# Attention scores with 64 rows of contraction: even and odd heads issued in turn into two PSUM banks that are open at once

## The chip, the core and the metric

One core of a Trainium2 chip runs the whole program. The metric is the device time of one execution in microseconds (us), taken as the median of several runs. TensorE does the matrix products and appears in the profile as PE (its weight loads apart, as PEld); VectorE is DVE, ScalarE is ACT, GpSimd is POOL, and SP is the engine that issues most of the DMAs.

## What is computed

Two transformer blocks one after the other on 256 tokens of width 1024, all in float32. Each block has attention and a mixture of experts. The change touches three sets of scores, all with heads of 64 values:

```python
# first block: an index that picks keys, then attention over the picked keys
rel = jax.nn.relu(jnp.einsum('bthd,bsd->bths', qib, ki).astype(jnp.float32))        # 8 heads of 64
s = jnp.einsum('bthd,btkhd->bthk', qb, ks).astype(jnp.float32) * (Dh ** -0.5)       # 8 heads of 64
# second block: neighbourhood attention
s = jnp.einsum('bhrqd,bhrjkd->bhrqjk', qg, kb).astype(jnp.float32) * (Dh ** -0.5)   # 8 heads of 64
```

The first block works in query blocks of 128 tokens, and the first of them sees 128 keys, the second 256. The neighbourhood attention has 256 keys for either half of the queries. Two more attentions are in the program and keep their code path: one over a memory (4 heads of 128) and one with 8 heads of 96.

## The kernel before

Every engine has its own instruction list, written out by hand in one order, and the engines meet at semaphores. TensorE's list goes through the program in stages: projections of the input (`linear`, L754: 128 query rows at a time, k tiles of 128), transposes (`turn`, L765), scores, turned probabilities, outputs (L798), and so on. Then come the experts: loops (`quads`, L879 to L954) that stream their weights from memory, and in the second block a loop over full tiles (L931 and L943) ahead of that.

PSUM is a ring of banks of 512 float32 columns, seven in the first block and eight in the second (`BANKS`). `plan_groups` lists every use of a bank in program order, with the engine that empties it. `opened(key)` takes the next bank of the list and waits until the group seven (or eight) places earlier has been read; `closed(mm)` lets the last product of the group raise `bank_filled`, for which the reader waits. ACT empties the index scores (relu, L1247), DVE the attention scores (scale and mask, L1628, then a maximum over each head, L1630); ACT then does the exponentials (L1290).

The operands of a 64-row head lie in pairs: head h is on partitions 0 to 63 where h is even and 64 to 127 where it is odd (`pair`, `pair_keys`). So an even head's product uses the upper 64 rows of the array and an odd head's the lower 64. Every float32 product shows up in the trace as two passes, each a LDWEIGHTS and a MATMUL: one `nc.tensor.matmul` counts as x2.

`score_heads` says which heads share a bank: 512 columns hold four heads of 128 keys or two of 256. Before the change it lists all even heads, then all odd ones: for 256 keys the banks hold [0, 2], [4, 6], [1, 3], [5, 7], and for 128 keys [0, 2, 4, 6], [1, 3, 5, 7]. TensorE fills one bank after the other. Below, a **run** is a row of passes on one half of the rows: 8 passes, then 8 on the other half. The four stretches are the index scores of query block 0 (`index_scores(0)`, 16 passes of 128 columns) and 1 (16 of 256), the first block's attention scores (`scores("dsa", ...)`, 16 of 128 and at once 16 of 256), and the neighbourhood scores (`scores("na", ...)`, 32 of 256). DVE, ACT and SP have work of their own beside each of them.

Of the kernel before, what the change touches and what calls it, by code (L numbers as in the profile page):

```python
# [29 lines left out]
HEADS = 8  # L30
# [192 lines left out]
def build_program(nc, A, out, dbg=None):  # L223
# [3 lines left out]
    for seg, listed in enumerate(groups):  # L227
        seen = {"act": sum(r == "act" for g in groups[:seg] for _, r in g),
                "dve": sum(r == "dve" for g in groups[:seg] for _, r in g)}
        base = sum(len(g) for g in groups[:seg])  # L230
        for n, (key, reader) in enumerate(listed):
            seen[reader] += 1
            group_at[key] = (seg, n, base + n + 1, reader, seen[reader])
# [8 lines left out]
    with ctx:  # L242
        def sb(name, shape, dt=F32):
            return ctx.enter_context(nc.sbuf_tensor(name, shape, dt))[:]
# [3 lines left out]
        def E(name):  # L248
            if name not in sems:
                sems[name] = ctx.enter_context(nc.semaphore(name))  # L250
            return sems[name]
# [8 lines left out]
        qiT = sb("qiT", [P, 4, S])  # L260
        kiT = sb("kiT", [P, S])
# [49 lines left out]
        tri, iota, tok_id, order = lists[:, 0:P], lists[:, P:2 * P], lists[:, 2 * P:2 * P + 2], lists[:, 2 * P + 2:]  # L311
# [60 lines left out]
        def slot_of(job):  # L372
            seg, j, (_, _, _, n, k) = job_at[job]
            s = j % SLOTS
            return ring[:, 2 * s:2 * s + 2, :].rearrange("p a n -> p (a n)")[:, 0:k * n]\
                .rearrange("p (k n) -> p k n", k=k)
# [353 lines left out]
        def _(pe):  # L730
            made = [0]

            def opened(key):

                seg, n, value, reader, _ = group_at[key]
                assert value == made[0] + 1, key
                if n >= BANKS[seg]:
                    _, _, _, before, count = group_at[groups[seg][n - BANKS[seg]][0]]
                    pe.wait_ge(E(f"bank_read_{before}"), count)
                return bank[:, n % BANKS[seg], :]  # L740

            def closed(ins):
                made[0] += 1
                ins.then_inc(E("bank_filled"), 1)

            def linear(key, job, lhs, t, c0=0, n=None):
                b = opened(key)
                _, _, (_, _, _, width, nk) = job_at[job]
                n = n or width
                w = slot_of(job)  # L750
                s, v = loaded_value(job)
                pe.wait_ge(E(f"weights_loaded{s}"), v)
                for k in range(nk):
                    mm = nc.tensor.matmul(b[:, 0:n], lhs(k, t), w[:, k, c0:c0 + n], start=(k == 0), stop=(k == nk - 1))  # L754
                closed(mm)

            def tok(src):
                return lambda k, t: src[:, k, t * P:(t + 1) * P]

            def turn(key, pieces, rows_=P):  # L760

                b = opened(key)
                for j, piece in enumerate(pieces):
                    m = piece.shape[-1]
                    tr = nc.tensor.transpose(b[0:m, j * P:(j + 1) * P], piece, ident[:])  # L765
                closed(tr)
# [8 lines left out]
                    turn_half_x(name, src, ready, before + t + 1, t)  # L775

            def scores(name, t, q, k, heads, nk, paired):
                for i, hs in enumerate(score_heads(heads, nk, paired)):
                    b = opened(f"{name}.s.{t}.{i}")
                    for j, h in enumerate(hs):  # L780
                        mm = nc.tensor.matmul(b[:, j * nk:(j + 1) * nk], q(h, t), k(h, nk), start=True, stop=True)  # L781
                    closed(mm)

            def prob_pieces(heads, nk):
                return [(h, kt) for h in range(heads) for kt in range(nk // P)]
# [20 lines left out]
            def pair(src):  # L806
                return lambda h, t: src[64 * (h % 2):64 * (h % 2) + 64, h // 2, t * P:(t + 1) * P]
# [156 lines left out]
            b = opened("cols")  # L964
# [39 lines left out]

            def index_scores(t):
                nk = (t + 1) * P
                for i, hs in enumerate(score_heads(HEADS, nk, True)):
                    b = opened(f"idx.{2 * t + i}")
                    for j, h in enumerate(hs):
                        half = 64 * (h % 2)  # L1010
                        mm = nc.tensor.matmul(b[:, j * nk:(j + 1) * nk], pair(qiT)(h, t), kiT[half:half + 64, 0:nk], start=True, stop=True)
                    closed(mm)

            def both_columns(name, jobs_, lhs, t, c0):
                for n in range(2):
# [15 lines left out]
            turn("kiT", [ki_twice[:, t, :] for t in range(2)])  # L1031
            copied(pe, "kiT")
            index_scores(0)
            z_columns(3, 0)
            index_scores(1)
            z_columns(3, 1)
            turn_x("memT", mem, "rows_ready", ready_value("memn") - 2)
# [6 lines left out]
            for g2 in range(2):  # L1044
                b = opened(f"mixT.{g2}")
                for j in range(2):
                    g = 2 * g2 + j
                    for k in range(2):
                        mm = nc.tensor.matmul(b[:, j * S:(j + 1) * S], Z[:, k, U0 + g * P:U0 + (g + 1) * P], poolm[:, g, k, :],
                                              start=(k == 0), stop=(k == 1))  # L1050
                closed(mm)
            copied(pe, "mixT.1")
            for g2 in range(2):
                b = opened(f"ypT.{g2}")
                for j in range(2):
                    g = 2 * g2 + j
                    mm = nc.tensor.matmul(b[:, j * S:(j + 1) * S], poolw[:, g, :], mixT[:, g, :], start=True, stop=True)
# [6 lines left out]
            for t in range(2):  # L1064
                scores("dsa", t, pair(qT), pair_keys(kT), HEADS, (t + 1) * P, True)
# [32 lines left out]
            for t in range(2):  # L1098
                scores("mem", t, lambda h, t: qT[:, h, t * P:(t + 1) * P], lambda h, nk: kmT[:, h, 0:nk], XH, S, False)
# [17 lines left out]
            for t in range(2):  # L1117
                turn_half_x("xT3", tmp, "xn_ready", 5 + t, t)
                copied(pe, f"xT3.{2 * t + 1}")
                b = opened(f"route1.{t}")  # L1120
                for k in range(KD):
                    mm = nc.tensor.matmul(b[:, 0:36], tok(hT)(k, t), rw1[:, k, :], start=(k == 0), stop=(k == KD - 1))
# [31 lines left out]
            for t in range(2):  # L1154
                scores("na", t, pair(qT), pair_keys(kT), HEADS, S, True)
# [76 lines left out]
        def _(act):  # L1232
# [116 lines left out]
            def index_scores(t):  # L1349
                nk = (t + 1) * P  # L1350
                for i, hs in enumerate(score_heads(HEADS, nk, True)):
                    copy(f"idx.{2 * t + i}", relu[t][:, hs[0]:hs[-1] + 1:2, 0:nk], lambda b: flat(b, len(hs), nk), ACT.Relu)
# [956 lines left out]
def score_heads(heads, nk, paired):  # L2309

    per = 512 // nk
    order = [h for parity in range(2) for h in range(parity, heads, 2)] if paired else list(range(heads))
    return [order[i:i + per] for i in range(0, heads, per)]


INPUTS = ['x', 'mem', 'mix_norm', 'w_in', 'pool_w', 'pool_scale', 'q_norm', 'k_norm', 'idx_k_norm', 'w_out',
# [41 lines left out]
```

## Time and profile before

| | |
|---|---|
| time, median of 3 runs | 1280.31 us (1280.3 to 1280.59) |
| the profiled execution: time | 1279.15 us |
| the profiled execution: span from first to last instruction | 1277.3 us |
| mean granted TensorE clock | 0.92 of 2.4 GHz |
| PE, DVE, ACT, POOL busy | 81%, 30%, 16%, 7% of the span |
| share of the chain that ended last | PE 64%, DMA 25%, DVE 6%, ACT 2% |

The time lies 1.85 us above the span, for what is around the first and the last instruction. A granted clock of 1.00 is 2.4 GHz, 0.50 is 1.2 GHz. Two passes of MATMUL may be in flight at the same time, so PE's busy time counts the union, and the mean duration of one is longer than the distance from one to the next.

### The profile page before, as it was taken

The numbers are of one execution on the slowest core, as the hardware profiler recorded it, in microseconds if no ns is written. First come the engines' busy times: TensorE is split into PE (matmuls) and PEld (weight loads), VectorE is DVE, ScalarE is ACT, GpSimd is POOL, SyncE is SP. The second block draws the span as 40 slices with busy tenths as digits, with TensorE's granted clock in tenths as the row PEclk, the third lists the DMA queues.
The fourth block names the chain that finished last, engine by engine and source line by source line (L and its number), as shares of the span: only waits on it lengthen the run. The fifth ranks groups of instructions, "written<-read, shape, count | busy, mean of one in ns | idle before, by whom it ended". The sixth has DMA issues, their size and how long they took to land.

```text
span 1277.3 us, 14078 instructions
## 1 busy us (share of the span) xinstructions
PE 1040.8 (81%) x5251; PEld 579.2 (45%) x5251; DVE 377.8 (30%) x872; ACT 210.3 (16%) x449; POOL 86.1 (7%) x144
## 2 busy tenths in 40 slices
PE   6999998866665666589999997899999999644554
PEld 3545533432221112144665544588788778211111
DVE  1694213143000000144723125522222222333113
ACT  2214202220100000021623112111111111000000
POOL 3000011101000000000000000101110110122000
PEclk9999998987888887889999997899999999887887
DMA  8551568873999999952488859789999997999993
GB/s 287 199 198 66 198 236 316 320 311 145 419 421 421 422 421 421 425 135 68 187 292 331 328 195 359 304 335 361 356 350 356 362 350 269 407 417 419 420 422 145
DMA packets 71144, 395.73 MB, mean 310 GB/s; under 512 B 16924, under 2 KB 19240, under 8 KB 39176
## 3 DMA queue, kind: packets, MB, share of 16 engines
q1 hardware_dynamic: 56056, 329.58, 66.1%
q0 software_dynamic: 11888, 54.19, 11.7%
q10 hardware_dynamic: 3168, 11.54, 2.2%
q8 instruction: 19, 0.31, 0.1%
q14 instruction: 13, 0.11, 0.0%
HBM read 347.05 MB, written 49.19 MB: 310 GB/s over the span
## 4 chain that ended last, share of the span: by engine, by line
PE 64%; DMA 25%; DVE 6%; ACT 2%; issue 2%; SPq 1%; DVEq 0%; ACTq 0%; POOLq 0%; POOL 0%
PE bank L754 27%; DMA wring<-in_w_pack 23%; PE bank L943 12%; PE bank L954 6%; PE bank L895 3%; PE bank L912 3%; PE bank L765 3%; PE bank L798 2%; PE bank L983 2%; PE bank L781 2%; SPq L469 1%; DMA wring<-in_pack_z.0 1%; DMA PR<-xn_dram,token_now 1%; PE bank L887 1%; DVE PT L1973 1%
## 5 line engine op out<-in xcount | busy, mean ns | idle before, releaser
L754 PE MATMUL bank<-wring,hT 128*128 128x512 f32 (+3 forms) x608 | 251.7, 575 | 8.5 <-DVEq L1521 3.8
L895 PE MATMUL bank<-wring,kT 128*32 128x512 f32 x832 | 126.8, 767 | 93.7 <-DMA wring<-in_w_pack 89.4
L754 PEld LDWEIGHTS bank<-wring,hT 128*128 128x128 f32 x608 | 114.6, 200 | 136.4 <-issue 127.6
L943 PEld LDWEIGHTS bank<-qT,wring 128*128 128x128 f32 x1408 | 162.2, 194 | 13.2 <-issue 13.2
L943 PE MATMUL bank<-qT,wring 128*128 128x128 f32 x1408 | 162.5, 277 | 2.8 <-DVE qT L1963 2.8
L895 PEld LDWEIGHTS bank<-wring,kT 128*32 128x32 f32 x832 | 30.1, 136 | 187.4 <-DMA wring<-in_w_pack 108.1
L954 PE MATMUL bank<-wring,PT 128*128 128x512 f32 x176 | 81.4, 606 | 1.3
L912 PE MATMUL bank<-wring,kiT 128*32 128x512 f32 x416 | 58.3, 710 | 17.7 <-DMA wring<-in_w_pack 15.8
L754 PE MATMUL bank<-wring,yT 128*128 128x512 f32 x160 | 71.1, 598 | 1.6 <-issue 0.9
L1973 DVE TENSOR_TENSOR PT<-bank,PT 128x256 f32<-128x256 f32 x22 | 9.3, 424 | 191.8 <-ACT PT L1324 191.8
L1963 DVE TENSOR_SCALAR qT<-bank,gs,modc 128x128 f32<-128x128 f32 x184 | 60.7, 402 | 3.0 <-PE bank L931 2.2
L1937 DVE TENSOR_TENSOR PT<-bank,PT 128x256 f32<-128x256 f32 x13 | 5.5, 425 | 188.3 <-ACT PT L1333 188.3
L919 PE MATMUL bank<-yT 128*128 128x512 f32 x104 | 48.1, 606 | 15.6 <-ACT yT L1338 15.6
L1247 ACT ACTIVATE wring<-bank 128x512 f32<-128x512 f32 (+3 forms) x40 | 21.9, 562 | 171.7 <-PE bank L754 169.7
L954 PEld LDWEIGHTS bank<-wring,PT 128*128 128x128 f32 x176 | 31.7, 190 | 38.1 <-issue 31.5
L1333 ACT ACTIVATE PT<-bank 128x256 f32<-128x256 f32 x13 | 5.0, 384 | 264.0 <-PE bank L895 264.0
L754 PEld LDWEIGHTS bank<-wring,yT 128*128 128x128 f32 x160 | 29.7, 190 | 41.0 <-issue 39.2
L653 POOL COPY token_now<-token_list 128x1 uint32 (+1 forms) x23 | 4.6, 202 | 521.2 <-DVEq L1521 313.6
L919 PEld LDWEIGHTS bank<-yT 128*128 128x128 f32 x104 | 18.7, 190 | 46.1 <-ACT yT L1338 27.5
L1315 ACT ACTIVATE PR<-bank 128x512 f32<-128x512 f32 x44 | 23.9, 594 | 94.5 <-PE bank L954 94.5
L912 PEld LDWEIGHTS bank<-wring,kiT 128*32 128x32 f32 x416 | 15.9, 127 | 51.3 <-issue 42.5
L1290 ACT ACTIVATE PR<-PR,st 128x256 f32<-128x256 f32 (+1 forms) x56 | 26.8, 481 | 34.8 <-DVEq L1521 34.8
(357 smaller groups left out, 976.9 us busy)
## 6 DMA issues: line engine op xcount, KB each, us to landing
wring<-in_w_pack SPq DMA_DIRECT2D x178, 1024.0 KB, 19.8
wring<-in_w_pack SPq DMA_DIRECT2D x22, 2048.0 KB, 9.5
y_dram<-gateB SPq DMA_DIRECT2D x8, 4096.0 KB, 19.5
wring<-in_w_ada POOLq DMA_DIRECT2D x24, 1024.0 KB, 7.0
y_dram<-PR ACTq DMA_DIRECT2D x22, 512.0 KB, 9.3
wring<-in_pack_z.0 SPq DMA_DIRECT2D x1, 2048.0 KB, 12.4
wring<-in_pack_z.2 SPq DMA_DIRECT2D x1, 2048.0 KB, 20.4
wring<-in_pack_z.3 SPq DMA_DIRECT2D x1, 2048.0 KB, 8.7
```

Of the source, the lines that this page charges most:

```text
L754: mm = nc.tensor.matmul(b[:, 0:n], lhs(k, t), w[:, k, c0:c0 + n], start=(k == 0), stop=(k == nk - 1))
L765: tr = nc.tensor.transpose(b[0:m, j * P:(j + 1) * P], piece, ident[:])
L781: mm = nc.tensor.matmul(b[:, j * nk:(j + 1) * nk], q(h, t), k(h, nk), start=True, stop=True)
L798: mm = nc.tensor.matmul(b[:, h * dv:(h + 1) * dv], PT[:, n, :], v(h, kt), start=(kt == 0), stop=(kt == nk // P - 1))
L895: mm = nc.tensor.matmul(bank[lane[j], 0, :], xqT[:, k, lane[j]], quad_w[:, g, j, (k % 4) * 512:(k % 4 + 1) * 512], start=(k == 0), stop=(k ...
L912: mm = nc.tensor.matmul(bank[lane[j], 2 + half, :], hidqT[:, f, lane[j]], quad_w[:, 2, j, f * D + half * 512:f * D + (half + 1) * 512], st ...
L919: mm = nc.tensor.matmul(bank[:, 4 + 2 * t + half, :], mix[:, t * P:(t + 1) * P], ysq[:, half, :], start=False, stop=False, skip_group_chec ...
L943: mm = nc.tensor.matmul(bank[:, 2, f * P:(f + 1) * P], item_gate_up(s)[:, k, f * P:(f + 1) * P], xT[:, s, k, :], start=(k == 0), stop=(k = ...
L954: mm = nc.tensor.matmul(bank[:, half, :], hidT[:, s, f, :], item_down(s)[:, f, half * 512:(half + 1) * 512], start=(f == 0), stop=(f == 1))
L983: mm = nc.tensor.matmul(bank[lane[j], 7, :], silc[:, k:k + 1].broadcast_to([P, SLAB]), w[:, 512 * j:512 * (j + 1)], start=(k == 0), stop=F ...
L1290: ins = nc.scalar.activation(PR[:, t, h, 0:nk], PR[:, t, h, 0:nk], ACT.Exp, bias=st[:, 400 + 8 * t + h:401 + 8 * t + h], accum_out=st[:, 4 ...
L1963: ins = V.tensor_scalar(xT[:, slot, k, :], bank[:, 6 + k // 4, (k % 4) * P:(k % 4 + 1) * P], gain[:, k:k + 1], shift[:, k:k + 1], ALU.mult ...
```

## The change

`score_heads` pairs the banks: for 256 keys the list is now [0, 2], [1, 3], [4, 6], [5, 7]; for 128 keys it stays. Where heads are paired, TensorE opens two banks, for the even and the odd list, and issues one product into each in turn; both are closed after the last pair. `opened` takes an argument for the second bank, whose number in the list is one ahead. The readers (ACT and DVE) walk the same new list, one bank after the other as before.

```diff
-            def opened(key):
+            def opened(key, ahead=0):
 
                 seg, n, value, reader, _ = group_at[key]
-                assert value == made[0] + 1, key
+                assert value == made[0] + 1 + ahead, key
...
             def scores(name, t, q, k, heads, nk, paired):
-                for i, hs in enumerate(score_heads(heads, nk, paired)):
+                listed = score_heads(heads, nk, paired)
+                if paired:
+                    for i in range(0, len(listed), 2):
+                        halves_of_rows(f"{name}.s.{t}", i, listed, q, k, t, nk)
+                    return
+                for i, hs in enumerate(listed):
...
+            def halves_of_rows(name, i, listed, q, k, t, nk):
+
+                even, odd = opened(f"{name}.{i}"), opened(f"{name}.{i + 1}", 1)
+                for j, (h0, h1) in enumerate(zip(listed[i], listed[i + 1])):
+                    first = nc.tensor.matmul(even[:, j * nk:(j + 1) * nk], q(h0, t), k(h0, nk), start=True, stop=True)
+                    second = nc.tensor.matmul(odd[:, j * nk:(j + 1) * nk], q(h1, t), k(h1, nk), start=True, stop=True)
+                closed(first)
+                closed(second)
...
 def score_heads(heads, nk, paired):
 
     per = 512 // nk
-    order = [h for parity in range(2) for h in range(parity, heads, 2)] if paired else list(range(heads))
-    return [order[i:i + per] for i in range(0, heads, per)]
+    if paired:
+        return [list(range(2 * i + parity, 2 * (i + per), 2)) for i in range(0, heads // 2, per) for parity in range(2)]
+    return [list(range(i, i + per)) for i in range(0, heads, per)]
```

`index_scores` has the same loop written out, with `idx.{2 * t + i}` and `idx.{2 * t + i + 1}` as its banks.

How TensorE's list changes is seen at two places. The first is TensorE's list from the end of the first projection of chunk 3 to the second one, with the index scores of query block 1 in between; kiT and qiT are the turned index keys and queries, and what a row waits for stands in brackets. Before:

```order
L754 MATMUL bank<-wring,hT 128x512 x7
L1011 MATMUL bank<-kiT,qiT 128x256 [waits bank_read_act]
L1011 MATMUL bank<-kiT,qiT 128x256
L1011 MATMUL bank<-kiT,qiT 128x256 [waits bank_read_act]
L1011 MATMUL bank<-kiT,qiT 128x256
L754 MATMUL bank<-wring,hT 128x512 [waits weights_loaded0,bank_read_act]
```

The second and third rows are the bank of heads 0 and 2, the next two an odd bank; the two banks between them, [4, 6] and [1, 3], read the same and are left out. With the change, where L1029 is the even head and L1030 the odd one:

```order
L754 MATMUL bank<-wring,hT 128x512 x7
L1029 MATMUL bank<-kiT,qiT 128x256 [waits bank_read_act]
L1030 MATMUL bank<-kiT,qiT 128x256
L1029 MATMUL bank<-kiT,qiT 128x256
L1030 MATMUL bank<-kiT,qiT 128x256
L754 MATMUL bank<-wring,hT 128x512 [waits weights_loaded0,bank_read_act]
```

The four middle rows are now two banks at once, filled in turn; the same four stand there a second time. The waits for free banks come once for each pair, ahead of its first product. The second place is TensorE's list at the attention scores of the first block, behind the turned keys (L765); here DVE had emptied some of the ring's banks. Before:

```order
L765 MATMUL bank<-ident,wring 128x128 x3
L781 MATMUL bank<-kT,qT 128x128 [waits bank_read_act]
L781 MATMUL bank<-kT,qT 128x128 x3
L781 MATMUL bank<-kT,qT 128x128 [waits bank_read_dve]
L781 MATMUL bank<-kT,qT 128x128 x3
L781 MATMUL bank<-kT,qT 128x256 [waits bank_read_dve]
L781 MATMUL bank<-kT,qT 128x256
L781 MATMUL bank<-kT,qT 128x256 [waits bank_read_act]
```

With the change (of the alternating rows the first of each are shown):

```order
L765 MATMUL bank<-ident,wring 128x128 x3
L793 MATMUL bank<-kT,qT 128x128 [waits bank_read_dve,bank_read_act]
L794 MATMUL bank<-kT,qT 128x128
L793 MATMUL bank<-kT,qT 128x128
...
L793 MATMUL bank<-kT,qT 128x256 [waits bank_read_act,bank_read_dve]
L794 MATMUL bank<-kT,qT 128x256
L793 MATMUL bank<-kT,qT 128x256
```

The wait for DVE, which stood ahead of the fifth product, now stands ahead of the first. The neighbourhood scores change as the 256-column ones here do, and no other engine's list has another operation or another length.

## Rows read from the trace of the kernel before

**Rows 1.** The page: its head, and the chain that ended last, by engine.

```profile
span 1277.3 us, 14078 instructions
PE 64%; DMA 25%; DVE 6%; ACT 2%; issue 2%; SPq 1%; DVEq 0%; ACTq 0%; POOLq 0%; POOL 0%
```

**Rows 2.** The chain that ended last: start us, us, what.

```profile
61.59 2.90 PE bank L1011 x16
...
71.55 1.75 PE bank L765 x16
73.30 27.47 PE bank L754 x64
...
110.47 4.07 PE bank L781 x30
...
606.65 4.91 PE bank L781 x32
611.57 15.66 PE bank L754 x40
627.22 1.75 PE bank L765 x16
...
676.47 6.91 PE bank L781 x32
```

**Rows 3.** PE's timeline at the four stretches: start us, us, engine, line, operation.

```profile
52.82 1.71 PE L1011 MATMUL bank<-kiT,qiT 64*128 64x128 f32 x16 [0.94 <-ACT kiT L1247]
54.46 0.70 PE L754 MATMUL bank<-wring,hT 128*128 128x512 f32 x1
...
61.52 2.97 PE L1011 MATMUL bank<-kiT,qiT 64*128 64x256 f32 x16
64.42 0.70 PE L754 MATMUL bank<-wring,hT 128*128 128x512 f32 x1
...
110.47 4.07 PE L781 MATMUL bank<-kT,qT 64*128 64x128 f32 x32 [0.84 <-ACT kT L1247]
114.47 0.70 PE L754 MATMUL bank<-wring,gateB 128*128 128x512 f32 x1
...
606.65 4.91 PE L781 MATMUL bank<-kT,qT 64*128 64x256 f32 x32 [1.07 <-ACT kT L1247]
611.49 0.59 PE L754 MATMUL bank<-wring,qiT 128*128 128x384 f32 x1
```

**Rows 4.** L781 in stretches: length, PE busy (xMATMULs in flight there), granted clock, DMA.

```profile
606.65:607.60 0.95, 0.95 (x4) 1.00 1.09 466
607.60:611.49 3.89, 3.89 (x29) 1.00 0.55 232
...
607.50:607.60 0.10, 0.10 (x2) 1.00 0.76 328
607.64:607.70 0.06, 0.06 (x3) 1.00 0.64 273
```

**Rows 5.** Timelines of DVE and ACT beside and behind the scores.

```profile
107.91 0.69 DVE L2078 TENSOR_TENSOR yT<-bank,cols 128x512 f32<-128x512 f32 x1 [0.17 <-PE bank L1057]
...
607.89 2.67 DVE L1628 SCALAR_TENSOR_TENSOR PR<-bank,wring 128x512 f32<-128x512 f32 x4 [5.72 <-PE bank L781]
...
613.04 2.48 DVE L1628 SCALAR_TENSOR_TENSOR PR<-bank,wring 128x512 f32<-128x512 f32 x4
...
616.94 1.59 ACT L1247 ACTIVATE wring<-bank 128x384 f32<-128x384 f32 x4
```

**Rows 6.** Waits from 92 to 115 us: who waited for whom, us in total, times, longest.

```profile
DVE yT L2078 <- PE bank L1057: 6.5, 2, 6.3
```

**Rows 7.** Waits of POOL (205 to 260 us), and the chain's longest DMA piece there.

```profile
POOL wring L642 <- PE bank L983: 33.3, 11, 9.8
```

```profile
222.41 6.96 DMA wring<-in_w_ada
```

More of the change, by code:

```diff
@@ L1006, in index_scores, with key_half @@
                 nk = (t + 1) * P
[L1007 to L1012, printed above, removed]
+                listed = score_heads(HEADS, nk, True)
+                def key_half(h, n):
+                    return kiT[64 * (h % 2):64 * (h % 2) + 64, 0:n]
+                for i in range(0, len(listed), 2):
+                    even, odd = opened(f"idx.{2 * t + i}"), opened(f"idx.{2 * t + i + 1}", 1)
+                    for j, (h0, h1) in enumerate(zip(listed[i], listed[i + 1])):
+                        first = nc.tensor.matmul(even[:, j * nk:(j + 1) * nk], pair(qiT)(h0, t), key_half(h0, nk), start=True, stop=True)
+                        second = nc.tensor.matmul(odd[:, j * nk:(j + 1) * nk], pair(qiT)(h1, t), key_half(h1, nk), start=True, stop=True)
+                    closed(first)
+                    closed(second)
             def both_columns(name, jobs_, lhs, t, c0):
```

## The prediction, made before the changed kernel ran

> **What bounds the kernel now.** I read the page's head and chain first: the profiled span is 1277.3 us, and PE holds 64% of the chain that ended last, DMA 25% [rows 1]. A change on PE pays only where PE is the chain. So the second view was the chain in order of time. It runs through the score stretches themselves (x30 or x32 on L781, x16 on L1011) and through the PE work right behind them: 27.47 us of projections after the index scores, 15.66 us after the neighbourhood scores, without a piece of another engine in between [rows 2]. The reader should see there that nothing but TensorE decides when these stages end.
>
> The third view is PE's timeline, which gives what each stretch costs from its first pass to the first pass of what follows [rows 3]: index block 0, 54.46 - 52.82 = 1.64 us; index block 1, 64.42 - 61.52 = 2.90; attention of block one, 114.47 - 110.47 = 4.00; neighbourhood, 611.49 - 606.65 = 4.84. Together 13.38 us, 1% of the time. The neighbourhood stretch ran at a granted clock of 1.00 [rows 4], that is 2.4 GHz.
>
> The fourth observation decides the size. Passes that cannot overlap have a known pace: the 96-row scores, 256 columns too, take 6.91 / 32 = 0.216 us a pass, and 128-column transposes 1.75 / 16 = 0.109 [rows 2]. At 0.216 the 32 neighbourhood passes would last 6.91 us, but they last 4.84. So even and odd heads overlap already, in part. How far follows from two stretches with the same columns. Let r be the distance from the start of one run of eight passes to the start of the next, and c the entry and exit cost. Then 2.90 = r + 8 x 0.216 + c and 4.84 = 3r + 8 x 0.216 + c, hence r = 0.97 and c = 0.20. A run alone would take 8 x 0.216 = 1.73. So the next run starts 0.97 us in, with about half of its predecessor still to do. The slices agree: in the first 0.95 us only 4 passes are in flight at all, and in the next 3.89 us 29 are; just before 607.60 two are in flight (one running, one draining), just after 607.64 three [rows 4]. For 128 columns, 1.64 = r' + 8 x 0.109 + c gives r' = 0.57. Check on the stretch not used yet: attention, 2 x 0.57 + 0.97 + 1.73 + 0.20 = 4.04 against 4.00 measured.
>
> My reading: the two halves of the array are independent streams, each at 0.216 (or 0.109) us a pass. TensorE can look past waiting passes, but only about four. With runs of eight, the other half stands idle for the first half of each run.
>
> **The change, part by part.** It removes no pass and adds none. Runs become two passes long (one float32 product), within the four that TensorE was seen to look past. Then both streams are fed all the time, and a stretch lasts half its passes at the lone pace, plus c, plus the delay d with which the second stream starts:
> - index block 0: 8 x 0.109 + 0.20 = 1.07 + d, saves 0.57 - d;
> - index block 1: 8 x 0.216 + 0.20 = 1.93 + d, saves 0.97 - d;
> - attention: 0.87 + 1.73 + 0.20 = 2.80 + d, saves 1.20 - d;
> - neighbourhood: 16 x 0.216 + 0.20 = 3.66 + d, saves 1.18 - d.
>
> The sum is 3.92 - 4d. No row shows d, so I bound it. From below: 0, since a third pass is in flight within 0.04 us of the place where the first run falls to four waiting [rows 4]. From above: the second stream starts only when both passes of the first product are through, 2 x 0.109 = 0.22 us where the stretch starts with 128 columns, 0.43 with 256, 1.30 in all; then the saving is 2.6. I take d = 0.1, near the lower end, since the start at the run boundary is the nearest row there is. The saving is 3.92 - 0.4 = 3.5 us.
>
> **Added waits.** The pair opens both banks ahead of its first product. In attention that is a wait for DVE's reading of ypT.0 in front of the first product, not the fifth, and for ypT.1 in front of the third bank. Behind such a wait all of PE would stand, and DVE behind PE. But DVE's last such reading starts at 107.91 and takes 0.69 [rows 5], so it is over at 108.6, and the stretch starts at 110.47, held by ACT's copies of the keys. In the other stretches the banks were emptied by copies for which PE has waited anyway. Price 0; it would be at most 0.69 if that cover were gone.
>
> **The readers.** The even stream keeps its pace, so the first bank closes at the same instant after the start as now; the others close earlier. DVE's first neighbourhood reading stays at 607.89 and its four take 2.67 us [rows 5]: it was and stays behind PE. Its chain of readings and maxima does not get shorter, and does not hold PE. What stands behind PE's next products: the first banks of the projections that follow (uq) need the first DVE readings, done one by one from 608.6, while PE would come to them at 611.49 - 1.1 = 610.4. Four banks later (ukv) PE comes at 616.6 - 1.1 = 615.5 (sixteen passes of 384 columns, an estimate of 0.32 each from 27.47 / 64 = 0.43 for 512, after 611.49), and the DVE reading that it needs starts at 613.04 and takes a quarter of 2.48 [rows 5]. Next y.4.0 needs ACT's first copy after 616.94, done by 617.4; its own sixteen passes of 0.43 end at 627.2, so PE comes to it at 620.3 - 1.1 = 619.2. The turned probabilities start at 627.22, now 626.1, and need ACT's exponentials, over at 616.94 [rows 2, 5]. The smallest cover is 1.8 us; none is used up.
>
> **Does the saving reach the end?** In the first block, the saving at the index (1.3 us) meets DVE's preparation of q and k. DVE waited 6.3 us for PE after it [rows 6], so it isn't late. Then the chain has DMA pieces, such as 6.96 us for the adaptive weights at 222.41. Those are asked for when TensorE frees a buffer: POOL waited 33.3 us, 11 times, for exactly that [rows 7]. They move with PE. I count all four savings to the end.
>
> **A rule against it.** The slices show passes of a later run starting while passes ahead of them wait: 29 in 3.89 us, where one stream could start 18 [rows 4]. The Trainium skill, in "TensorE: Matmul & The Clock Gate", Part 3, holds that matmuls start and end strictly in program order, without reordering. By that rule, the present neighbourhood scores could overlap only at the three run boundaries, one pass each: (32 - 3) x 0.216 + 0.20 = 6.5 us, against 4.84 measured. The trace does not agree with it.
>
> **The sum.** The profiled execution took 1279.15 us (span 1277.3 and 1.85 around it); minus 3.5 it would be 1275.7. The median of the runs stands 1.16 above the profiled one, so I forecast 1280.31 - 3.5 = 1276.8. Anything under 0.2%, 2.6 us, counts as no change.
>
> **Rivals.**
> 1. Starts in program order. Alternation still overlaps: the second pass of an even product with the first of the odd one, and so on. Then d is one pass, 0.11 or 0.22, 0.65 in all, and the time is 1280.31 - 3.27 = 1277.0. This is what the skill's rule above would give. Against it stands the 4.84. Chance 0.1; it lies within the forecast's own range.
> 2. Part of it is lost: two streams of 128 columns ask for a pass each 0.055 us, and none of the rows shows that kept up. If issue caps them at the present average, (1.64 - 0.20) / 16 = 0.09, index block 0 gains nothing and attention only 4.00 - (1.44 + 1.73 + 0.20) = 0.63. The gain is 0.97 + 0.63 + 1.18 - 3 x 0.1 = 2.5 us, 1277.8. The 256-column stretches ask for one each 0.108 us, the pace of ordinary 128-column work. Chance 0.14.
> 3. A wait takes the place: a DMA or DVE step that I take to move with PE does not, and block one's 2.5 us end there, leaving the neighbourhood's 1.1: 1279.2. For it: DMA holds a quarter of the chain. Against it: the rows on POOL's waits. Chance 0.08.
> 4. Slower: the overlap is lost. What TensorE does now is to switch halves after eight passes; if a change of halves at every product made it finish one before it starts the other, every pass would cost its lone pace: 1.94 + 3.66 + 5.4 + 7.1 = 18.1 against 13.4 us, 4.7 more, 1285.0. The point from which it decides: with 48 products, a price above 3.5 / 48 = 0.07 us per switch makes it a loss. For it: no row shows an order with short runs. Against it: in the overlapped slices passes of both halves alternate in execution without a gap. Chance 0.06.
>
> **How the numbers follow.** The forecast with rival 1 has 0.72 (gain 2.6 to 3.9; with 0.5 us for the spread between executions, 1275.9 to 1278.2). Range for 8 in 10: 1275.8 to 1279.0, which takes in rival 2 and some of rival 3. Faster by over 0.2%: 0.72 and 0.04 of rival 2, whose time lies at that bound, 0.76. Slower: rival 4, 0.06. The same: the rest, 0.18.
>
> **What the new profile would show.** Neighbourhood scores of about 3.8 us up to the next projection, attention 2.9, index 1.2 and 2.0; from the second pass on three or more in flight; DVE's first reading still 1.24 us after the stretch's start; the projections behind at their old lengths, and the turned probabilities without a wait. The forecast is wrong if the stretches stay at 4.84 and 4.00 (no more overlap), or if they shrink and a DMA piece further on grows by as much.

## The result, and the profile of the changed kernel

The changed kernel took 1273.81 us in the median (15 runs, 1270.85 to 1281.68), the kernel before 1280.59 beside it (15 runs, 1278.4 to 1285.05): ratio 0.9958, 95% interval 0.9943 to 0.9974. Three more measurements of it gave 0.9955, 0.9965 and 0.9949. The mean of the four is 5.5 us faster, more than the 3.5 forecast, and the median lies 2.0 us below the range's lower end. Part of these 2.0 us belongs to this sample: by its ratio the time would be 1280.31 x 0.9958 = 1274.9, 0.9 below the range, and the three later medians (1274.83, 1275.61, 1274.91) are 0.2 to 1.0 below it.

The page of the profiled execution (1270.85 us, the fastest of the fifteen), beside [rows 1]:

```profile
span 1269.0 us, 14085 instructions
PE 64%; DMA 25%; DVE 6%; ACT 2%; issue 2%; SPq 1%; DVEq 0%; ACTq 0%; POOLq 0%; POOL 0%
```

The four stretches on PE's timeline, beside [rows 3] (start us, us, engine, line, operation; L793 and L1029 are even heads, L794 and L1030 odd ones):

```profile
51.49 0.37 PE L1029 MATMUL bank<-kiT,qiT 64*128 64x128 f32 x1 [0.94 <-ACT kiT L1267]
51.50 0.37 PE L1030 MATMUL bank<-kiT,qiT 64*128 64x128 f32 x1
...
52.58 2.41 PE L754 MATMUL bank<-wring,hT 128*128 128x512 f32 x5
...
59.65 0.48 PE L1029 MATMUL bank<-kiT,qiT 64*128 64x256 f32 x1
...
61.58 1.98 PE L754 MATMUL bank<-wring,hT 128*128 128x512 f32 x4
...
107.62 0.37 PE L793 MATMUL bank<-kT,qT 64*128 64x128 f32 x1 [0.85 <-ACT kT L1267]
...
110.44 2.84 PE L754 MATMUL bank<-wring,gateB 128*128 128x512 f32 x6
...
601.61 0.48 PE L793 MATMUL bank<-kT,qT 64*128 64x256 f32 x1 [1.07 <-ACT kT L1267]
601.61 0.48 PE L794 MATMUL bank<-kT,qT 64*128 64x256 f32 x1
...
605.26 5.43 PE L754 MATMUL bank<-wring,qiT 128*128 128x384 f32 x16
```

From the first pass to the next operation: 52.58 - 51.49 = 1.09 us (before 1.64), 61.58 - 59.65 = 1.93 (2.90), 110.44 - 107.62 = 2.82 (4.00), 605.26 - 601.61 = 3.65 (4.84). The sum is 9.49 against 13.38: 3.9 us saved. The odd stream starts 0.00 to 0.01 us behind the even one, and each goes on at 0.11 us a pass of 128 columns and 0.216 of 256.

DVE's first reading comes 602.85 - 601.61 = 1.24 us after the start, as in [rows 5], and behind the scores nothing waits: the two chain pieces there are as long as in [rows 2].

```profile
602.85 2.48 DVE L1648 SCALAR_TENSOR_TENSOR PR<-bank,wring 128x512 f32<-128x512 f32 x4 [5.72 <-PE bank L794]
```

```profile
70.46 27.47 PE bank L754 x64
...
605.33 15.66 PE bank L754 x40
620.99 1.75 PE bank L765 x16
...
670.24 6.91 PE bank L786 x32
```

From the start of the neighbourhood scores to the next block of unpaired scores it is 670.24 - 601.61 = 68.63 us, and was 676.47 - 606.65 = 69.82: 1.19 us less, exactly the stretch. So the saving is carried. More appears 165 us behind the start of the neighbourhood scores, in the projections and transposes ahead of block two's expert loop. In the chain of the kernel before:

```profile
772.14 2.56 PE bank L754 x16
774.70 1.72 PE bank L765 x8
...
777.92 11.68 PE bank L754 x32
```

and of the changed one:

```profile
765.90 2.00 PE bank L754 x16
767.90 0.89 PE bank L765 x8
...
770.30 10.62 PE bank L754 x32
```

The same passes take 2.56 + 1.72 + 11.68 = 15.96 us before and 2.00 + 0.89 + 10.62 = 13.51 after. Slices of 2 us around the stage's start show why (length, PE busy, granted clock, DMA share, GB/s). Before:

```profile
770.14:772.14 2.00, 0.00 (x1) 1.00 0.97 391
772.14:774.14 2.00, 2.00 (x15) 0.81 1.03 426
774.14:776.14 2.00, 2.00 (x11) 0.50 1.04 424
...
782.14:784.14 2.00, 2.00 (x4) 0.63 0.99 408
```

After:

```profile
763.90:765.90 2.00, 0.00 (x0) 1.00 0.93 375
765.90:767.90 2.00, 2.00 (x18) 1.00 1.02 420
...
769.90:771.90 2.00, 1.60 (x14) 1.00 1.03 424
771.90:773.90 2.00, 2.00 (x6) 0.50 1.07 438
773.90:775.90 2.00, 2.00 (x4) 0.64 1.00 414
```

Before, TensorE spends 2 x (0.38 + 4 x 1 + 0.74) = 10.2 us at 1.2 GHz (each term is how far a slice's clock lies from 1.00 towards 0.50; four slices of before are at 0.50, three of them left out here), after 2 x (1 + 0.72) = 3.4. In both TensorE stood idle in the slice ahead of the stage, with its clock still at 1.00. The passes are the same and the engine was as idle ahead of them; what has changed is the place in the stage at which the clock falls, and for how long.

The profiled pair differs by 8.3 us. 3.9 are the stretches and 2.45 this stage; 1.3 (52.82 - 51.49) is there before the first changed instruction and is no effect of the change. The last 0.65 us lie in places where two executions of one kernel differ as well: between 211 and 306 us (from 207 in the changed kernel), for one, this profile took 93.52 us against 94.62, and the other three of the changed kernel 96.11, 96.61 and 96.85.

### The profile page after: what moved, and what is told of

Read it like the earlier page. It is cut to its first block, busy times and chain, and to the rows that moved or that the text cites. A ratio compares the mean times of both kernels' runs of the same rounds, so it can differ in the third digit from the quotient of the medians.

```text
span 1269.0 us, 14085 instructions
## 1 busy us (share of the span) xinstructions
PE 1035.0 (82%) x5251; PEld 572.8 (45%) x5251; DVE 377.8 (30%) x872; ACT 210.2 (17%) x449; POOL 86.2 (7%) x144
## 4 chain that ended last, share of the span: by engine, by line
PE 64%; DMA 25%; DVE 6%; ACT 2%; issue 2%; SPq 1%; DVEq 0%; ACTq 0%; POOLq 0%; POOL 0%
PE bank L754 27%; DMA wring<-in_w_pack 23%; PE bank L957 13%; PE bank L968 6%; PE bank L926 3%; PE bank L909 3%; PE bank L765 3%; PE bank L812 2%; PE bank L997 2%; SPq L469 1%; DMA wring<-in_pack_z.0 1%; DMA PR<-xn_dram,token_now 1%; PE bank L786 1%; PE bank L901 1%; DVE PT L1993 1%
```

## The experiments

All were timed against the kernel before on the same chip, in one to five rounds. Two theories stood after the result. **Streams and carriage**: the stretches save 3.9 us, all of which reaches the end, and the rest is scatter between executions. **Streams and clock**: the stretches also shift where TensorE is granted half its clock, and this gives more. The rivals of the prediction were still to be told apart as well.

### The same two kernels again

No edit: each kernel a second time (and below a third, a fourth), under a new label.

> The kernel before, unchanged, against itself. Theory A (the change is worth what its four stretches lose, 3.9 us, and what was measured beyond that is the granted clock, which differs from execution to execution): ratio 1.000, but single executions 3 to 6 us apart, the slower ones at a lower mean granted clock; with time against clock on one line. Theory B (the change gives more than the stretches, through a wait or a clock window further on): executions of one kernel lie close together, within 1 us as the first three did, and the clock does not sort them.

> The changed kernel again. Both theories: index scores, attention scores and neighbourhood scores as in its first profile, 1.0, 1.9, 2.8 and 3.65 us. Theory A: at the same mean granted clock it lies 3.9 us under the kernel before, ratio near 0.997. Theory B: ratio 0.995 or lower, 6 us or more, also at the same clock.

Measured: 1281.39 against 1280.54, ratio 1.0004 (0.9993 to 1.0015), and 1274.83, ratio 0.9955 (0.9938 to 0.9972). The stretches and the stage came out again as above: 15.97 us of PE pieces in the first, 13.51 in the second. So the lengths come back in a second profile of either kernel. The time of the changed kernel again lies further down than the first theory has it (ratio near 0.997).

### Short runs, without alternation

```diff
 def score_heads(heads, nk, paired):
 
     per = 512 // nk
-    order = [h for parity in range(2) for h in range(parity, heads, 2)] if paired else list(range(heads))
-    return [order[i:i + per] for i in range(0, heads, per)]
+    if paired:
+        return [list(range(2 * i + parity, 2 * (i + per), 2)) for i in range(0, heads // 2, per) for parity in range(2)]
+    return [list(range(i, i + per)) for i in range(0, heads, per)]
```

This is the whole edit, made to the kernel before: the new list of heads, but one bank filled after the other, in the index scores too. That gives runs of four passes at 256 columns and, as before, of eight at 128.

> The banks in the new order ([0, 2], [1, 3], [4, 6], [5, 7]), but filled one after the other, so runs of 4 passes for 256 columns; 128 columns stay as before, with runs of 8. If TensorE starts a pass of the other half past up to three waiting ones, a run of four hides nothing: index block 1 falls from 2.90 to 1.95 us, the neighbourhood scores from 4.84 to 3.7, attention from 4.00 to 3.4, index block 0 stays at 1.64. Gain at the same clock 2.7 us, ratio 0.998. If what counts is that both banks are open at once and products alternate (rival), these stretches stay at 2.90, 4.84 and 4.00 and the ratio at 1.000.

Measured: 1275.16, ratio 0.9954 (0.9937 to 0.9971), 5.9 us faster where 2.7 were expected. Its profiled execution was the slowest of the seven (1280.39 us, mean clock 0.907), so mainly the stretches are read from it. They are 1.64, 2.03, 3.36 and 3.75 us, 10.78 in all, 2.6 less than before.

```profile
51.87 1.71 PE L1011 MATMUL bank<-kiT,qiT 64*128 64x128 f32 x16 [0.93 <-ACT kiT L1247]
...
60.58 2.10 PE L1011 MATMUL bank<-kiT,qiT 64*128 64x256 f32 x16
...
605.38 3.83 PE L781 MATMUL bank<-kT,qT 64*128 64x256 f32 x32 [1.07 <-ACT kT L1247]
609.13 1.24 PE L754 MATMUL bank<-wring,qiT 128*128 128x384 f32 x3
```

Runs of four overlap almost fully at 256 columns: 3.75 is only 0.10 us, half a pass, more than 3.65, where runs of eight cost 1.19 more. That agrees with the reading of TensorE as looking past about four waiting passes; at 128 columns no run has runs of four. Two open banks are needed only where a bank holds four heads, at 128 columns (1.64 against 1.09).

The whole time is another matter. This kernel saves 2.6 us in the scores and was as fast as the change, which saves 3.9. The 3.3 us between 2.6 and 5.9 are the largest gap of any kernel here, and its one profile, of an execution 5.2 us above its median, doesn't show where the median run wins them.

### The change with its saving filled up again

```diff
                     second = nc.tensor.matmul(odd[:, j * nk:(j + 1) * nk], q(h1, t), k(h1, nk), start=True, stop=True)
+                if t == 1 and i == len(listed) - 2:
+                    for _ in range(3):
+                        second = nc.tensor.matmul(odd[:, j * nk:(j + 1) * nk], q(h1, t), k(h1, nk), start=True, stop=True)
```

The last odd product of each stretch is made three times more (in `index_scores` 3 - t times), into the same columns. Order and banks of the change stay; its time goes back in.

> The changed kernel with 11 odd products repeated into the same columns at the ends of the four stretches: 3 of 128 columns, 2, 3 and 3 of 256 columns, at 0.22 and 0.43 us each 4.1 us of TensorE in all. Theory A (only the length of the stretches counts): back to the time before at the same clock, ratio 1.000. Theory B (the gain beyond 3.9 us comes from somewhere else in the change): it stays 2 to 3 us under the kernel before, ratio 0.998.

Measured: 1282.16, ratio 1.0013 (1.0001 to 1.0026). The stretches are 1.76, 2.79, 4.11 and 4.95 us, 13.61 in all against 13.38, and the stage is back at 15.96. So the gain goes with the lengths: the order of the readers and the two banks held open bring none by themselves. If anything the kernel is slower, 1.7 us (0.1 to 3.3) for 0.2 us of longer stretches.

### One block alone

```diff
-                listed = score_heads(heads, nk, paired)
-                if paired:
+                turns = name not in ['dsa']
+                listed = score_heads(heads, nk, paired, turns)
+                if paired and turns:
...
+    if paired and not turns:
+        order = [h for parity in range(2) for h in range(parity, heads, 2)]
+        return [order[i:i + per] for i in range(0, heads, per)]
```

The first kernel has the change in the neighbourhood scores alone (its index scores are as before too), the second, with `'na'` in place of `'dsa'`, in the first block alone. The readers walk the matching lists.

> Alternation in the neighbourhood scores alone; index and attention scores of block one as before. Both theories: that stretch 3.65 us instead of 4.84, nothing else of the stretches. Step theory (the gain there shifts where TensorE's clock falls to half behind it, in the stage from the last output projection of block two to its expert loop; the two profiles of the changed kernel have 8.8 us at half clock there, three profiles with the old length 13.5): the two stretches of that stage take 4.4 and 11.15 us instead of 5.8 and 12.2, and the whole gains 3.4 to 3.6 us, ratio 0.9973. Proportional theory (chance in the clock): 1.2 us, ratio 0.9991, and that stage as often long as short.

> Alternation in the index and attention scores of block one alone; the neighbourhood scores as before, 4.84 us. Step theory: the stage ahead of block two's expert loop stays at 5.8 and 12.2 us, the gain is that of the three stretches, 2.7 us less 0 to 1 us that the waits ahead of block one's expert loop take back, ratio 0.998 to 0.9985. Proportional theory of a gain half as large again everywhere: 4 us, ratio 0.9969.

Measured: 1277.46 against 1281.08, ratio 0.9978 (0.9962 to 0.9994), 2.8 us; and 1279.04, ratio 0.9984 (0.9972 to 0.9995), 2.0 us. By the stretches alone it should be 1.2 and 2.7. The order is the other way round, but each figure lies inside its interval (0.8 to 4.9, and 0.6 to 3.6), so the times alone settle nothing. Both profiles show a second place with two forms, the last pass over weights of block one's expert loop and the 128 passes of projections that follow. The chain of the neighbourhood-only kernel there, the projections of the kernel before, and the chain of the first-block-only kernel:

```profile
531.05 3.67 PE bank L927 x32
...
548.75 52.79 PE bank L754 x128
```

```profile
549.79 53.41 PE bank L754 x128
```

```profile
530.07 3.67 PE bank L927 x32
...
769.53 3.10 PE bank L754 x16
772.63 1.72 PE bank L765 x8
775.86 12.81 PE bank L754 x32
```

The same 32 passes take 3.67 us or 5.37, and the 128 behind them 52.8 or 53.4, 2.3 us less together in the quick form. Their windows in the kernel before and in the last of the three (length, busy time of PE, PEld, DVE, ACT, POOL, then granted clock, DMA share, GB/s) show the clock, 0.68 against 1.00:

```profile
530.40:535.77 5.37, 5.34 (x32) 1.56 (x32) 0.00 (x0) 0.00 (x0) 0.00 (x0) 0.68 0.98 418
```

```profile
530.07:533.74 3.67, 3.64 (x32) 1.10 (x32) 0.00 (x0) 0.00 (x0) 0.00 (x0) 1.00 1.01 429
```

The later stage takes 2.05 + 1.72 + 12.22 = 15.99 us in the neighbourhood-only kernel, against the forecast of the step theory, which had its gain there. In the first-block-only kernel it has a third form, 3.10 + 1.72 + 12.81 = 17.63 us. The time changes in steps at such places: 13.5, 16.0 or 17.6 us here.

### The saving given back in small parts

```diff
                     second = nc.tensor.matmul(odd[:, j * nk:(j + 1) * nk], q(h1, t), k(h1, nk), start=True, stop=True)
+                if name == "na.s.1" and i == len(listed) - 2:
+                    for _ in range(1):
+                        second = nc.tensor.matmul(odd[:, j * nk:(j + 1) * nk], q(h1, t), k(h1, nk), start=True, stop=True)
```

One added product, then two, at 0.43 us each.

> The changed kernel with one odd product (two passes, 0.43 us) repeated at the end of the neighbourhood scores: that stretch 4.08 us. Step theory: the stage ahead of the expert loop gives it back in part or takes more, but not 0.43 with certainty; still nearer the short lengths (4.4 and 11.15), ratio 0.9955 to 0.996. Proportional theory: 0.43 us slower than the changed kernel, and the stage unchanged.

> The same with two odd products, 0.86 us: that stretch 4.52 us, two thirds of the way back to 4.84. Step theory: the stage flips to its long form somewhere between 0.43 and 1.29 us of filling, and with it 2.4 us are lost at once: ratio either 0.9958 or 0.998. Proportional theory: 0.86 us slower than the changed kernel, ratio 0.9962.

Measured: 1278.43 against 1281.08, ratio 0.998 (0.9966 to 0.9994), and 1276.34, ratio 0.9967 (0.9954 to 0.998). The neighbourhood stretch lasts 4.09 and 4.52 us, as filled in. In both profiles, with 0.44 or 0.88 us of added work, the stage takes 16.0 us and no longer 13.5. The first expectation, a stage that stays short, missed. That the one with more work is the faster in the median stays open: their intervals overlap, and one execution each was profiled.

### Work added to the kernel before

```diff
                         mm = nc.tensor.matmul(b[:, j * nk:(j + 1) * nk], q(h, t), k(h, nk), start=True, stop=True)
+                    if name == "na" and t == 1 and i == 3:
+                        for _ in range(3):
+                            mm = nc.tensor.matmul(b[:, j * nk:(j + 1) * nk], q(h, t), k(h, nk), start=True, stop=True)
```

No part of the change, only three or five more products (1.3 or 2.16 us) in the neighbourhood scores; and beside them each kernel once more. If the clock decides, some added length should cost less than it lasts, or win.

> The kernel before with the last odd product of the neighbourhood scores repeated three times into the same columns: 6 passes more, 1.30 us (4.84 to 6.14). Step theory: what the stage ahead of block two's expert loop costs depends on where in it the clock falls, and all that lies there moves by 1.30; so its two stretches (18.0 us together in the kernel before, 15.5 in the changed one) take another of their lengths, and the total moves by 1.3 us and -2.5, 0 or +1.7 besides. Proportional theory: 1.3 us slower, ratio 1.0010, the stage at 18.0.

> The same with five repeats, 10 passes, 2.16 us (4.84 to 7.00). Step theory: a delay of 2.2 us is to bring the fall of the clock to about the place in the stage where the changed kernel has it with 1.19 us less; then the stage takes 15.5 us instead of 18.0 and the added work costs nothing: ratio 0.9995 to 1.0000. Proportional theory: 2.2 us slower, ratio 1.0017, the stage at 18.0.

> The changed kernel once more, for its time and a third profile. Step theory: again 15.5 us in the stage and 3.65 in the neighbourhood scores, ratio 0.9955. Chance in the clock: the stage at 18.0 now and then, here with even odds, ratio anywhere between 0.9955 and 0.997.

> The kernel before once more, for a third profile of it. Step theory: the stage at 18.0 us as in both others. Chance: 15.5 or 18.0 with even odds.

Measured, all against 1280.69: three more 1283.95, ratio 1.0015 (0.9994 to 1.0036); five more 1279.95, 1.0008 (0.999 to 1.0026); the changed kernel 1275.61, 0.9965 (0.9952 to 0.9977); the kernel before 1280.81, 1.0008 (0.9996 to 1.002). With five more products the stage has the changed kernel's form, piece for piece, though 8.5 us later:

```profile
774.43 2.00 PE bank L754 x16
776.43 0.90 PE bank L765 x8
...
778.83 10.62 PE bank L754 x32
```

Its slices are those of the changed kernel too:

```profile
778.43:780.43 2.00, 1.60 (x14) 0.99 1.02 416
780.43:782.43 2.00, 2.00 (x6) 0.50 1.02 420
782.43:784.43 2.00, 2.00 (x4) 0.65 1.06 449
```

The 2.16 us that the scores lost came back as 2.45 in this stage. By its interval (1.3 us faster to 3.3 slower) the time of this kernel doesn't exclude the full 2.2 us, so it is the rows that carry this, not the median. With three more products the stage takes the third form, 3.67 + 1.72 + 12.21 = 17.60 us. The third profile of the changed kernel has the quick form at 530 us (3.67 us, then 52.81 for the 128 passes) and the middle form here (2.04 + 1.73 + 12.22 = 15.99). So one kernel takes one branch or the other, and the two places together come out the same, 2.3 us under the kernel before.

### The added work elsewhere, and on the changed kernel

The five added products in `scores("mla", ...)` of the kernel before (unpaired, some 70 us later), and in the neighbourhood scores of the changed kernel.

> The kernel before with five products repeated at the end of the 96-row scores instead of the neighbourhood scores: 10 passes, 2.16 us more in a stretch that the change never touches, 70 us nearer the stage ahead of block two's expert loop. If only the delay of that stage counts (step theory), it takes 15.5 us again instead of 18.0 and the run is about as fast as the kernel before, ratio 0.9998 to 1.001. If the neighbourhood scores themselves matter for it, the stage stays at 18.0 and the run is 2.2 us slower, 1.0017.

> The changed kernel with five odd products repeated at the end of the neighbourhood scores, 2.16 us, so that stretch is 5.81, 0.97 longer than in the kernel before. Step theory: the stage's short form is lost and it lies between where the kernel before has it and where 1.3 us more put it, so 18.0 to 19.7 us; against the changed kernel 2.2 and 2.4 to 4 us slower, 4.6 to 6.3 in all: ratio 0.9995 to 1.0007. Proportional theory: 2.2 us slower than the changed kernel, ratio 0.9976.

> The changed kernel once more. Both forms seen so far are 2.3 us shorter than in the kernel before over two places taken together, the first stages of block two and the stage ahead of its expert loop (94.3 us before; 91.9 and 92.0 changed). Step theory: 91.9 to 92.0 again, in one form or the other, ratio 0.9952 to 0.9962. If the sum is 94.3 in this profile, or the ratio 0.997, the extra gain is chance.

Measured, all against 1281.63: 1281.09, ratio 1.0006 (0.9992 to 1.002); 1281.03, 0.9999 (0.9987 to 1.0012); the changed kernel a fourth time 1274.91, 0.9949 (0.9932 to 0.9966). In other scores 2.16 us again cost nothing measurable (1.0 us faster to 2.6 slower, which takes in 2.2 as well): the stage took 13.52 us. On the changed kernel the same 2.16 us cost the whole gain, 5.4 us against the mean of its four measurements and 6.4 against the one of the same session. Its stage is the long one:

```profile
770.35 3.27 PE bank L754 x16
773.62 1.72 PE bank L765 x8
776.84 12.65 PE bank L754 x32
```

```profile
770.35:772.35 2.00, 2.00 (x12) 0.62 1.02 422
...
782.35:784.35 2.00, 2.00 (x3) 0.50 1.02 420
```

Six slices are at 0.50 and the next one at 0.96, so with the first slice that is 2 x (0.76 + 6 + 0.08) = 13.7 us at 1.2 GHz. 17.64 - 13.51 is 4.1 us more in the stage, and 4.1 + 2.2 = 6.3 in all.

### All runs together

For each kernel, against the kernel before, in us: the stretches (or added passes), the two places from its one profile (from the start of the last pass of block one's expert loop to the neighbourhood scores, 76.25 us in the kernel before, and the stage ahead of block two's loop with its short gaps), their sum, and what the ratio says.

| kernel | scores | two places | sum | measured (95%) |
|---|---|---|---|---|
| changed, four times | -3.9 | -2.3 | -6.2 | -5.4, -5.8, -4.5, -6.5 |
| pairs one by one | -2.6 | -0.4 | -3.0 | -5.9 (-8.1 to -3.7) |
| filled up again | +0.2 | 0.0 | +0.2 | +1.7 (0.1 to 3.3) |
| neighbourhood only | -1.2 | -2.3 | -3.5 | -2.8 (-4.9 to -0.8) |
| first block only | -2.7 | -0.7 | -3.4 | -2.0 (-3.6 to -0.6) |
| changed, one more | -3.5 | +0.2 | -3.3 | -2.6 (-4.4 to -0.8) |
| changed, two more | -3.0 | 0.0 | -3.0 | -4.2 (-5.9 to -2.6) |
| before, three more | +1.3 | +1.7 | +3.0 | +1.9 (-0.8 to 4.6) |
| before, five more | +2.2 | -2.4 | -0.2 | +1.0 (-1.3 to 3.3) |
| before, five more in mla | +2.2 | -2.3 | -0.1 | +0.8 (-1.0 to 2.6) |
| changed, five more | -1.7 | +1.9 | +0.2 | -0.1 (-1.7 to 1.5) |

The scores alone miss by up to 3.3 us (pairs one by one), and by themselves they would have five added products cost 2.2 us and the changed kernel with them win 1.7. With the two places every row but one comes within 1.7 us of what was measured. The exception is the pairs one by one, 2.9 us off and outside the interval: the account of the two places doesn't cover that kernel. In its profiled execution, the slowest, three more pieces on the chain have a long form, such as 5.42 us for 3.81 at 804 us, so it has places of this kind that the table leaves out.

A single execution scatters by 1.5 to 3 us, mostly in the routing stage between 211 and 306 us. There the kernel before took 94.62, 97.02 and 96.27 us in its profiles, at granted clocks of 0.83, 0.80 and 0.76, so the clock goes along with it, but not in strict order.

The form of the stage isn't drawn at random. Thirteen of the seventeen profiles have the slow last pass near 530 us (5.37 us), and in them the form goes by the time from the start of that pass to the start of the stage: 13.5 us long after 240.6 to 240.7 us (three profiles of the changed kernel), 16.0 after 241.2 to 242.0 (the three of the kernel before, filled up again, one and two more), 17.6 after 242.9 to 243.1 (three more before, five more on the changed), and 13.5 again after 244.0 and 244.1 (the two with five more before). With the quick last pass (3.67 us) it is 16.0 after 238.3 us, twice, and 17.6 after 239.5. The start of the stage alone doesn't sort them: the changed kernel had 13.5 at 771.21, the kernel before 16.0 at 772.14 and, with five more products, 13.5 at 774.43.

## Why the prediction was right in direction and too small

- **Streams and look-ahead: borne out.** The formula gave 1.07, 1.93, 2.80 and 3.66 us plus d; measured were 1.09, 1.93, 2.82 and 3.65. The runs of four, 0.10 us above alternation, agree with the depth.
- **The delay d: mis-sized.** I took 0.1 us a stretch; it is 0.01 at most. The saving was 3.9 us, not 3.5. This alone would have left the time inside the range (1276.4).
- **Added waits and readers: right.** Price 0, and DVE's first reading came 1.24 us in. The filled kernel has all of them and gains nothing.
- **Carriage: right as far as it went.** 1.19 us of 1.19 arrived at 670 us. Of block one's saving (2.7 us) the last pass of its expert loop shows 2.7 too: it starts at 530.40, 532.48 and 530.84 us in the kernel before and at 525.21, 528.41, 529.79 and 530.57 in the changed one, 531.24 and 528.50 in the mean, though single ones scatter as widely as they differ. With the stretches filled up again the gain is gone.
- **Rival 1 (starts in program order): out.** The odd stream does not start a pass later. The rule weighed in the prediction, from the Trainium skill's "TensorE: Matmul & The Clock Gate", Part 3, doesn't hold here either: by it the neighbourhood scores in runs of four would overlap at seven boundaries and last (32 - 7) x 0.216 + 0.20 = 5.6 us, and they lasted 3.75.
- **Rival 2 (a cap on 128 columns): out.** The pairs follow each other in 0.11 us, a pass each 0.055. **Rival 3 (a wait takes the place): out**, by the carriage above. **Rival 4 (a price per change of halves): out**; it is below what can be seen.
- **The sum: the step that failed.** It was the old time minus the stretches, as if everything behind them kept its length and only moved. The passes kept their number and their order, but not their clock. A term was missing, taken as nothing without a reason: the two places where TensorE's clock is at half during work on the chain, 2.3 us less after the change. With it the sum is 1280.31 - 3.9 - 2.3 = 1274.1, worked out afterwards; I could have seen from the profile that such places exist (0.68 in the loop's last pass, 0.50 in slices of the stage), but not the sign of what a shift does to them. That the shift fell on the gaining side is luck: the same change with 2.16 us more ahead of the stage gains nothing. The range should have been wider on both sides by the size of one step, 2.4 us.

What stays open: why the distance from one place to the next puts the stage into one form or another (the runs show the forms, not the rule); the 0.7 us by which the mean of four measurements stays below the 6.2 of the table, of which 0.25 us show behind the stage (487.8 us to the end before, 488.0 in the changed kernel, both means of the profiles); and the 5.9 us of the pairs one by one. Of each kernel with added or partial work one execution was profiled, so its row rests on that one.

## What to carry to other kernels

Where two products use different halves of TensorE's rows, issue them so that neither half gets more than about four float32 passes in a row (measured at 256 columns; at 128 only two and eight were): the pair then runs at about twice the pace of one half. If a bank's layout already gives runs of four, one bank after the other is enough, and no second bank need be open: here that simpler kernel measured as fast as the change. And when TensorE carries the chain, price a saving with the uncertainty of a clock step (here 2.4 us in one stage, beside 3.9 saved), and test it by adding passes as well as by taking them away.

## What the hardware showed that was not expected

- Two float32 products on different row halves start within 0.01 us of each other and keep their lone pace both (0.11 us a pass at 128 columns, 0.216 at 256), their weight loads included: between 601.61 and 605.26 us the groups of the changed kernel are (xcount, busy us, mean ns)

```profile
L793 PEld LDWEIGHTS bank<-kT,qT 64*128 64x128 f32 x16 | 2.9, 187 | 1.6 <-ACT kT L1267 1.3
L794 PEld LDWEIGHTS bank<-kT,qT 64*128 64x128 f32 x16 | 2.9, 187 | 0.0
```

  32 loads of 187 ns are 6.0 us, done within 3.65 beside each other.
- The same extra work can cost less or more than it lasts: 2.16 us of added passes cost 0.8 and 1.0 us on the kernel before (zero and 2.2 both lie inside the intervals), and 5.4 us against the mean of the changed one.
- The same passes on the same data last 13.5, 16.0 or 17.6 us in one stage, with 3.4, 10.2 or 13.7 us at 1.2 GHz in it; and 3.67 or 5.37 us in the last pass of a loop.
